# Order and hold points of the first transfers of a hybrid attention and convolution layer, with a replanned order of work

## The edit

The sync queue sends the constants first, then x0, and holds the angles of window 0, w_ukv and the identity until piece za0 has landed, the other angles until zc0, and x2 and the rest of the small inputs until za1, the last piece. x1 goes to the GpSimd queue behind w_uq, in two halves instead of four quarters, as x2 and x3 do. Two small tiles (idf, posk_i) get another place in memory, which lifts two waits of `za` in window 1. TensorE waits for Aabs before the first use of it. `plan` gets new arrival times, paces, REST and LIVE, so the order of the steps changes throughout.

```diff
--- before.py
+++ after.py
@@ -129,7 +129,7 @@
 
 
 PE, ACT, DVE, POOL = range(4)
-PACE = {PE: 0.93292, ACT: 0.89012, DVE: 0.92028, POOL: 1.1225}
+PACE = {PE: 0.93292, ACT: 0.90357, DVE: 0.91987, POOL: 1.1208}
 ADD = {DVE: 0.69}
 WORK = {"uk": [{DVE: 1.6, PE: 1.3}, {DVE: 0.4}],
         "trq": [{DVE: 1.15}, {DVE: 1.1}, {DVE: 1.2}, {ACT: 3}, {DVE: 0.35}],
@@ -329,8 +329,8 @@
         after(*[(("cv", m - 2, j), 3) for j in range(4)])
     elif kind == "za" and st == 0:
         after(last(("xs", m, 0)))
-    elif kind == "za" and st == 4 and m == 1:
-        after(last(("kvw", 0, 0)), last(("uk", 0, 0)))
+    elif kind == "za" and st == 4 and m == 2:
+        after(last(("kvw", 0, 0)))
     elif kind in ("cq", "q"):
         n = 5 * m + (0 if kind == "cq" else b + 1)
         if n >= 2:
@@ -462,18 +462,19 @@
         self.todo, self.live, self.yields, self.banks, self.now = list(items), live, yields, banks, []
 
 
-REST = {"xs": 0.098185, "uk": 2, "trq": 1, "kvw": 1, "cn": 0, "cv": 0, "q": -0.35129, "za": -0.076961,
-        "xkl": 6, "kvs": 4, "trk": 1, "kv": -0.04956, "end": 0.23011, "s": 0.29864, "e": 0.3, "k": -0.39436,
-        "v": 0, "epw": 0, "wc": 0.52264, "out": 0}
-LIVE = {"cv": (14, 3), "q": (2, 3), "za": (1, 0), "kv": (3, 3), "wc": (13, 2), "out": (5, 2)}
+REST = {"xs": 0.098185, "uk": 1, "trq": 0, "kvw": 1, "cn": 1, "cv": 0, "q": -0.35129, "za": -0.076961,
+        "xkl": 8, "kvs": 5, "trk": 1, "kv": -0.063031, "end": 0, "s": 0.29864, "e": 0, "k": -0.51427, "v": 0,
+        "epw": 0, "wc": 0.89752, "out": 0}
+LIVE = {"cv": (14, 4), "q": (2, 4), "za": (1, 0), "kv": (6, 3), "wc": (11, 3), "out": (5, 2)}
 LAG = 0.32051
 LOAD = 5.85663
 
 
-ARRIVES = ((("xs", 0, 0), 0, 6.0), (("trq", 0, 0), 0, 14.0), (("uk", 0, 0), 0, 18.0), (("za", 0, 0), 0, 18.0),
-           (("cq", 0, 0), 0, 22.0), (("q", 0, 0), 0, 26.5), (("cv", 0, 0), 0, 36.0), (("xs", 1, 0), 0, 33.0),
-           (("trq", 1, 0), 0, 40.0), (("kvw", 0, 0), 0, 46.0), (("cv", 0, 0), 2, 40.0), (("cv", 0, 0), 3, 43.5),
-           (("cv", 0, 2), 0, 50.5), (("cv", 0, 2), 2, 54.0), (("cv", 0, 2), 3, 57.5), (("za", 0, 2), 0, 61.0))
+ARRIVES = ((("xs", 0, 0), 0, 6.0), (("za", 0, 0), 0, 16.5), (("cq", 0, 0), 0, 20.0), (("q", 0, 0), 0, 23.5),
+           (("trq", 0, 0), 0, 22.0), (("uk", 0, 0), 0, 24.0), (("cv", 0, 0), 0, 31.0), (("xs", 1, 0), 0, 37.0),
+           (("cv", 0, 0), 2, 41.0), (("cv", 0, 0), 3, 44.5), (("cv", 0, 2), 0, 51.0), (("trq", 1, 0), 0, 54.0),
+           (("cv", 0, 2), 2, 55.0), (("cv", 0, 2), 3, 58.0), (("za", 0, 2), 0, 61.5), (("xs", 2, 0), 0, 71.0),
+           (("kvw", 0, 0), 0, 74.0))
 
 
 class Course:
@@ -486,7 +487,7 @@
     def loads(self, step, end):
 
         (kind, a, b), st = step
-        if kind == "xs" and st == (7 if a == 1 else STEPS["xs"] - 1) and 1 <= a < NM - 1:
+        if kind == "xs" and st == STEPS["xs"] - 1 and a == 2:
             self.land(("xs", a + 1, 0), end, 2 * LOAD)
         elif kind == "xkl":
             for G in ((0,), (1, 2))[st]:
@@ -606,6 +607,7 @@
 PIECES = {"za0": 448, "cq0": 0, "cc0": 1472, "cx0": 1984, "zc0": 2496, "cb0": 960, "cc1": 1728, "cx1": 2240,
           "zc1": 2752, "cb1": 1216, "za1": 704}
 LATE_PIECES = ("za0", "za1", "cc1", "cx1", "zc1", "cb1")
+X1_BEHIND = "cq0"
 VW = 130
 CONST = {}
 _n = 0
@@ -717,7 +719,7 @@
         return xo1 if m == 1 else xo
 
     def rows0_in(m, c):
-        return "xo%d" % c if m == 0 else ("xi%d" if m == 1 else "xo%d") % (c - c % 2)
+        return "xo%d" % c if m == 0 else ("xi%d" if m == 1 else "xo%d") % (c - c % 4)
 
     def angles(q):
         w = slice(0, 1) if q == 0 else slice(1, 4)
@@ -732,11 +734,11 @@
     wukv_f = A("wukv_f", [128, 4, 256], F32)
     wukv_g = A("wukv_g", [128, 4, 256], F32)
     xo1 = A("xo1", [128, 8, 520], F32)
+    idf = A("idf", [128, 128], F32)
+    posk_i = A("posk_i", [128, 64], I32)
+    assert pos[0] <= qreg + 28672
     pos[0] = qreg + 28672
     n0 = A("n0", [128, 1024], I32)
-    pos[0] = sreg + 4096
-    idf = A("idf", [128, 128], F32)
-    posk_i = A("posk_i", [128, 64], I32)
     pos[0] = sreg + 8192
     wkv_f = A("wkv_f", [128, 8, 192], F32)
 
@@ -863,10 +865,9 @@
                 for c in range(8):
                     sp.dma_start(out=xo[:, c, :], in_=D["x_ownT"][m, :, c, :]).then_inc(*dma("xo%d" % c, m))
                 return
-            for c in range(0, 8, 2):
-                if m >= 2:
-                    sp.wait_ge(*on("xh", 0 if m == 2 else 2, c + 1))
-                sp.dma_start(out=rows0(m)[:, c:c + 2, :], in_=D["x_ownT"][m, :, c:c + 2, :]).then_inc(
+            for c in (0, 4):
+                sp.wait_ge(*on("xh", 0 if m == 2 else 2, c + 3))
+                sp.dma_start(out=rows0(m)[:, c:c + 4, :], in_=D["x_ownT"][m, :, c:c + 4, :]).then_inc(
                     *dma(rows0_in(m, c), m))
 
         def load_angles(m):
@@ -885,21 +886,24 @@
                 sp.wait_ge(*on("fin", m - 1, 7))
             sp.dma_start(out=x1[:], in_=D["x_resT"][m]).then_inc(*dma("x1in", m))
 
+        sp.dma_start(out=cpp[:], in_=D["consts"]).then_inc(*dma("cpp"))
         load_xo(0)
-        sp.dma_start(out=cpp[:], in_=D["consts"]).then_inc(*dma("cpp"))
+        sp.wait_ge(*on("wp_za0"))
         load_angles(0)
         sp.dma_start(out=flat(wukv_f[:]), in_=D["w_ukv"]).then_inc(*dma("wukv"))
         sp.dma_start(out=idf[:], in_=D["ident"]).then_inc(*dma("idf"))
-        load_xo(1)
+        sp.wait_ge(*on("wp_zc0"))
         for m in range(1, NM):
             load_angles(m)
+        sp.wait_ge(*on("wp_za1"))
+        load_xo(2)
         sp.dma_start(out=posk_i[:], in_=D["pos_kv"]).then_inc(*dma("posk"))
         sp.dma_start(out=invf[:], in_=D["inv_freq"].partition_broadcast(128)).then_inc(*dma("invf"))
         sp.dma_start(out=g_kr_b[:], in_=D["g_k"][128:192].partition_broadcast(128)).then_inc(*dma("gkr"))
         sp.dma_start(out=wkv_f[:], in_=D["w_kvc"]).then_inc(*dma("wkv"))
         for (kind, a, b), st in order:
-            if kind == "xs" and st == 0 and 1 <= a < NM - 1:
-                load_xo(a + 1)
+            if kind == "xs" and st == 0 and a == 2:
+                load_xo(3)
             elif kind == "epw":
                 load_x1(0)
             elif kind == "pg" and st == 8:
@@ -1001,6 +1005,8 @@
                                     start=n == 0, stop=n == 1)
                 ins.then_inc(*sig("qs", a, b))
                 evacuated(pe, "qp", a, b)
+                if a == 0:
+                    pe.wait_ge(*on("Aabs", 0, 0))
                 pe.wait_ge(*on("qn", a, b))
                 pe.matmul(bank("qp", a, b)[:, :], lhsT=Aabs[:, b, :], rhs=qn[b % 2][:], start=True,
                           stop=True).then_inc(*sig("qpmm", a, b))
@@ -1476,9 +1482,7 @@
                 gated(xhs[a % 2][:, c, :], rows0(a)[:, c, :], const("g_in", c), rstd[:]).then_inc(*sig("xh", a, c))
             elif kind == "za" and st == 4:
                 dve.wait_ge(*on("eza", a, b))
-                if a == 1:
-                    dve.wait_ge(*on("posf"))
-                elif a == 2:
+                if a == 2:
                     dve.wait_ge(*on("w_kv"))
                 tt(sza[:, a, b, :], bank("za", a, b)[:, :], ez[place[("ez", a, 0, b)] - 8][:], ALU.mult).then_inc(
                     *sig("sza", a, b))
@@ -1702,6 +1706,10 @@
             pool.dma_start(out=w_own[name][:], in_=D["w_" + name]).then_inc(*dma("wp_" + name))
             if name == "cq0":
                 pool.dma_start(out=w_uq[:], in_=D["w_uqx"]).then_inc(*dma("w_uq"))
+            if name == X1_BEHIND:
+                for c in (0, 4):
+                    pool.dma_start(out=xo1[:, c:c + 4, :], in_=D["x_ownT"][1, :, c:c + 4, :]).then_inc(
+                        *dma(rows0_in(1, c), 1))
         pool.dma_start(out=idb[:], in_=D["ident"]).then_inc(*dma("idb"))
         pool.dma_start(out=maskb[:], in_=D["masks"]).then_inc(*dma("maskb"))
         for (kind, a, b), st in order:
```

## The program it belongs to

```python
def hybrid_layer(x, p_i, ...):
    h = rms_norm(x, g_in)
    c_q, c_kv, k_pe, z_a, cb, cc, cx, z_c = split(h @ w_in)      # widths 256 128 64 512 4x512
    q = (rms_norm(c_q, g_cq) @ w_uq)                             # 4 heads of 128 + 64 (rotary)
    k_nope, v = split(rms_norm(c_kv, g_ckv) @ w_ukv)             # k_pe shared by the heads
    q, k = rms_norm(q, g_q), rms_norm(k, g_k)                    # then rotary on the last 64
    o_attn = causal_block_attention(q, k, v)                     # softmax over up to 8192 keys
    y_attn = rms_norm(o_attn * silu(z_a), g_oa)
    u = causal_depthwise_conv(cc * cx, conv_w)                   # 3 taps
    y_conv = rms_norm(cb * u * silu(z_c), g_oc)
    x = x + concat([y_attn, y_conv]) @ w_o
    gate = sigmoid(rms_norm(x, g_pl) @ w_plg)
    return x + gate * (p_i @ w_pl)
```

## The kernel as it stood

| what | before |
|---|---|
| time, median of 3 runs (lowest to highest) | 921.75 us (920.87 to 922.62) |
| the profiled execution: its time, and the span of its slowest core | 922.34 us, 920.8 us |
| spans of the eight cores | 911.9 to 920.8 us |
| busy: PE, ACT, DVE, POOL | 846.1, 702.7, 419.7, 176.7 us |
| share of PE in the chain that ended last | 78% |
| moved by DMA, mean over the span | 58.38 MB, 63 GB/s |

### Profiler output for the unedited kernel

One profiled execution on the slowest core, in us unless ns is written; L12 is line 12 of the kernel. 1 busy time (PEld: TensorE's weight loads), 2 busy tenths in 40 slices (PEclk: granted clock), 3 DMA queues, 4 the chain that ended last, 5 costly groups with the idle time before them and its releaser, 6 DMA issues.

```text
span 920.8 us, 22089 instructions; the slowest of 8 cores (911.9 to 920.8 us)
## 1 busy us (share of the span) xinstructions
PE 846.1 (92%) x6796; PEld 518.3 (56%) x6796; DVE 419.7 (46%) x740; ACT 702.7 (76%) x1335; POOL 176.7 (19%) x282
## 2 busy tenths in 40 slices
PE   2699889999978899899999999999999999999987
PEld 0264454555856676577566666654555555666633
DVE  3389697867677747444112000125425335101066
ACT  3474958877466787877999999967867768999936
POOL 3000000000244667435322220120000100201200
PEclk9899999999989899999999999999999999999989
DMA  8992020043256425520293000000401423000002
GB/s 203 202 200 72 1 94 1 1 74 65 42 98 108 78 48 93 93 48 2 35 170 108 2 2 1 2 2 1 179 17 52 145 93 101 4 2 1 3 0 93
DMA packets 15231, 58.38 MB, mean 63 GB/s; under 512 B 2320, under 2 KB 2448, under 8 KB 12304
## 3 DMA queue, kind: packets, MB, share of 16 engines
q0 software_dynamic: 5328, 29.13, 18.5%
q1 hardware_dynamic: 9792, 27.83, 8.9%
HBM read 77.70 MB, written 8.39 MB: 93 GB/s over the span
## 4 chain that ended last, share of the span: by engine, by line
PE 78%; issue 6%; ACT 6%; DVE 5%; DMA 3%; POOL 1%; DVEq 0%; ACTq 0%; SPq 0%; POOLq 0%
PE bk L1075 13%; PE bk L1091 13%; PE bk L1077 12%; PE bk L928 10%; PE bk L1153 6%; PE bk L1126 5%; PE bk L939 5%; PE bk L1033 4%; PE bk L1034 2%; DMA wo_cq<-w_cq 2%; ACT pt L1343 2%; PE bk L1164 1%; PE bk L1047 1%; DMA xo<-x_ownT 1%; ACT sqk L1322 1%
## 5 line engine op out<-in xcount | busy, mean ns | idle before, releaser
L1343 ACT ACTIVATE pt<-bk,rstdk 128x512 bf16<-128x512 f32 (+3 forms) x640 | 366.6, 629 | 19.8 <-PE bk L1091 13.7
L1091 PE MATMUL bk<-Vp,pt 128*128 128x129 bf16 x2176 | 235.7, 220 | 3.4 <-ACT pt L1343 2.0
L1091 PEld LDWEIGHTS bk<-Vp,pt 128*128 128x128 bf16 x2176 | 170.8, 98 | 117.3 <-issue 11.7
L1075 PE MATMUL bk<-QpT,KcT 128*128 128x512 bf16 (+3 forms) x640 | 221.6, 347 | 6.2 <-ACT pt L1343 2.5
L1077 PE MATMUL bk<-QrT,KrT 128*128 128x512 bf16 (+3 forms) x640 | 222.0, 348 | 0.0
L1691 POOL TENSOR_TENSOR pt<-pt,maskb 128x256 bf16<-128x256 bf16 x128 | 86.5, 683 | 289.1 <-ACT pt L1343 283.9
L1627 DVE RECIPROCAL rsum<-bk 128x2 f32<-128x2 f32 x32 | 5.4, 169 | 209.0 <-PE bk L1091 208.9
L1075 PEld LDWEIGHTS bk<-QpT,KcT 128*128 128x128 bf16 x640 | 61.9, 97 | 33.9 <-issue 24.8
L1033 PE MATMUL bk<-w_kv,xk 128*128 128x192 bf16 x512 | 78.0, 249 | 3.0 <-ACT cst L1293 1.5
L1034 PE MATMUL bk<-xk 128*128 128x128 bf16 x512 | 76.6, 222 | 0.0
L1077 PEld LDWEIGHTS bk<-QrT,KrT 128*128 128x128 bf16 x640 | 62.0, 97 | 4.1
(11 more groups left out here) (182 smaller groups left out, 1325.7 us busy)
## 6 DMA issues: line engine op xcount, KB each, us to landing
xk<-x_kvT POOLq DMA_DIRECT2D x16, 1024.0 KB, 9.1
outT<-outst SPq DMA_DIRECT2D x32, 256.0 KB, 2.1
xo<-x_ownT SPq DMA_DIRECT2D x12, 520.0 KB, 18.0
x<-x_resT SPq DMA_DIRECT2D x3, 2048.0 KB, 9.0
xo<-x_ownT SPq DMA_DIRECT2D x8, 260.0 KB, 7.4
s_w_o<-w_o POOLq DMA_DIRECT2D x1, 2048.0 KB, 16.3
s_w_plg<-w_plg POOLq DMA_DIRECT2D x1, 2048.0 KB, 28.3
x1z<-x_resT SPq DMA_DIRECT2D x1, 1536.0 KB, 7.6
```

Source lines behind the costliest of these rows:

```text
L1075: pe.matmul(ps[:, c0:512], lhsT=KcT[:, kb * 128:(kb + 1) * 128], rhs=QpT[a][:, h, c0:512], start=True, stop=False)
L1091: ins = pe.matmul(bank(use, a, h)[:, 256 * (q % 2):256 * (q % 2) + 129], lhsT=pt[:, b % NPT, 128 * q:128 * q + 128], rhs=Vp[:, kb, 0:129], ...
L1343: act.activation(out=pt[:, b % NPT, c0:512], in_=bank("S", a, b)[:, c0:512], func=AF.Exp, scale=rstdk[:, kb, h:h + 1], bias=0.0).then_inc( ...
```

## Measured

The kernel needs nearly the same time, 0.2% less.

| | before | after |
|---|---|---|
| time, median of 20 runs each (lowest); the 3 runs shown above are among the 20 | 922.32 us (920.05) | 920.75 us (918.92) |
| ratio, 95% interval | | 0.998, 0.9973 to 0.9986 |
| the same comparison a second time, for an experiment below | | 0.999, 0.9979 to 1.0 |
| the profiled execution: its time, and the span of its slowest core | 922.34 us, 920.8 us | 920.93 us, 919.4 us |
| busy: PE, ACT, DVE, POOL | 846.1, 702.7, 419.7, 176.7 us | 838.4, 701.1, 422.1, 181.1 us |

The change makes the kernel faster by 0.1 to 0.2%, 1 to 2 us, where 3.2 us were forecast; the interval of the first comparison leaves out 1, that of the second reaches it. In the lines shown here the numbers of `after` are 4 to 6 higher than those of before.

What follows compares the result with a forecast made beforehand. The prediction took the kernel as bound by its first transfers up to 75 us. Its terms, -3 - 1.5 + 0.5 + 0.8 = -3.2 us, gave 918.5 us, 8 times in 10 between 914.0 and 923.5.

Steps and rivals of the forecast that it cites:

- the sooner weights: At the first transfers, with x1 moved behind w_uq, w_za and w_cq land about 3 us sooner, on the path: -3 us.
- The filled wait for cqn: With w_cc ready earlier, the new order fills part of TensorE's 4.7 us wait before cqn: -1.5 us.
- Given back until 75 us: VectorE is full from 60 to 70 us and x1 itself comes later: +0.5 us.
- Later stages: After 200 us only the replanned order acts, 3 us either way, put at zero; head start lost there: +0.8 us.
- The slower outcome: Keys and first attention tiles wait, 2.5% more idle from 200 to 400 us, 5 us: about 924.5 us; chance of slower 0.19.

## Review

### Why the prediction was wrong

The forecast was 918.5 us, 3.2 us faster, by -3 (w_za and w_cq land sooner) - 1.5 (TensorE's wait for cqn filled) + 0.5 (given back until 75 us) + 0.8 (lost after 200 us). The time came at 920.75 us, 1.6 us faster in the medians, inside the range of 914.0 to 923.5 us and on the forecast side; as ratios it is 0.2% in the first comparison and 0.1% in the second, against 0.35%. That the direction came true is in part luck: the term that carried it, the sooner weights, brought nothing that can be measured.

**Main cause.** The earlier arrival of the two weights was almost wholly eaten by three transfers that the change holds until w_za has landed: the angles of window 0, w_ukv (512 KB) and the 64 KB identity for the transpose of w_uk. TensorE starts with w_za 5.0 us sooner (17.8 against 22.8 us, median of the cores) and with w_cq 7.0 us sooner, and then stands 6.7 to 12.0 us, by core, for the identity. On the slowest core that is issued at 19.0 us and lands at 39.1 us, while VectorE has cqn ready at 37.6 us; the product that reads it starts at 40.25 us, behind the transpose. In the median the first product with w_uq starts 2.0 us sooner (38.7 against 40.7 us). With the old transfers under the new order of work it starts at 38.8 us, so even these 2.0 us are the order's. With the first hold alone taken away it starts at 34.5 us, and the kernel takes 0.9962 of the time before (0.995 to 0.9974), beside 0.999 (0.9979 to 1.0) for the change on the same chip: 2.2 us of difference in the medians and 2.6 us by the ratios, about what the forecast missed. The identity is not alone in this. Sent ahead of the hold by itself it brought 0.6 us at the first product and nothing at the end (0.9983, 0.9971 to 0.9995), as TensorE then stood 7.9 us, on the slowest core, for w_ukv, which VectorE scales behind the held angles.

What is left, 1 to 2 us, is no more than the new order may give by itself: with the old transfers it took 0.9991 of the time before (0.9979 to 1.0003).

**The step that failed** is the 3 us of w_za and w_cq, "and this lies on the path". They came sooner by more than 3 us, but the path no longer ran through them. Under the new order the new transfers brought 0.1 us at the first product with w_uq, and under the old one they cost 4.0 us at the end. The estimate of 3 us for x1 alone was fair: without the first hold, w_za and w_cq start 2.1 and 4.5 us sooner than before. The diff showed the hold ahead of the angles, w_ukv and the identity, and the prediction looked only at what the pieces gain from it. It should have asked who reads what is held and when: in TensorE's order the transpose stood ahead of every product with w_uq.

**The filled wait for cqn, 1.5 us.** The wait of 4.7 us did vanish, but into the wait for the identity. What there is of this gain is the new order's, 1.9 us at the first product with w_uq under the old transfers (38.8 against 40.7 us), and w_cc has no part in it. On one core of each, about half of it comes from the sum of squares of cq, which starts 0.4 us ahead of the transpose and not 0.4 us behind it. The other half comes from the steps between it and that product, which take 4.3 us and not 5.1: ScalarE's load of a table, 1.28 us, stands ahead of rq in the kernel before and behind it in the new order. The new transfers need this order: under the old one they make the kernel slower, 1.0042 (1.0025 to 1.0058), since the sum of squares itself then waits for the identity.

**Given back until 75 us, 0.5 us.** More was given back, and by the new order, not by the later x1. By 50 us TensorE has started 100 matmuls on the slowest core, against 86 in the kernel before; by 75 us the median of the cores is 227 against 252, and 226 with the old transfers under the new order. In the new order TensorE stands 4.1 us for QpT near 70 us, ahead of which VectorE does 5 us of steps on the angles of the other windows; in the old one, which has these steps about 4 us earlier, it stands 2.05 us for ez. Beside the longer stop the granted clock is lower too, 0.66 over 70 to 80 us, where it was 0.83.

**Later stages, 0.8 us lost.** Between kernels of the same order the lead at the restart near 72 us came through to the end: without the hold, 1.5 us more of it than in the change and 2.2 to 2.6 us at the end; new transfers under the old order, 4.4 us later and 4.0 us. So nothing of a lead is seen to be lost. But the change had no lead over the kernel before to lose. As far as the matmuls started tell, it makes its gain behind 75 us, where the prediction put zero for the new order: the median of the cores is 227 against 252 at 75 us, 921 against 925 at 200 us and 6692 against 6685 at 884 us. The new order with the old transfers runs the same way (226, 919, 6695). How many of these matmuls are worth how much time, and which wait ends later for it, stays open. The slower outcome, more idle time from 200 to 400 us, came in part: on the slowest core TensorE idles 25.0 us there against 21.8, but starts 1810 matmuls against 1808, at a granted clock of 0.98 against 0.96. The prediction priced this outcome at 924.5 us; its own 5 us against a gain of 3 make 923.75 us.

The strongest rival is that VectorE and the later stages set the end whatever happens before. It falls with the kernel without the hold, whose end moved by 2.2 to 2.6 us. In part it is right: of the 4.2 us which that kernel gains at the first w_uq, 1.5 us are left at the restart near 72 us; on four cores TensorE waits 1.8 to 3.0 us in between for w_cc and w_cx, which had been no wait in the change's profile.

A hold on one queue also doesn't give what it lets out later a free way. The Trainium skill, "DMA: Bandwidth & Descriptors", section "Issuing engines are not separate DMA queues", states that transfers started by the sync and GpSimd engines run on the same 16 DMA engines and interleave. The trace agrees: the identity, on the sync queue, took 20.1 us to land while the GpSimd queue still held ten pieces of w_in, w_uq and x1, and 6.7 us in the kernel in which it was sent ahead of them.

### What to carry to other kernels

Before a transfer is held to make room for another, find its first reader in each engine's order and compare the time when it will now land with the time when that engine gets there; TensorE stood up to 12.0 us here for a tile of 64 KB, and 10.2 us in the kernel before for a piece of 1 MB. If the order of work is planned from assumed arrival times, read the real landings from the trace again after each change of the transfers: the new order was planned with w_ukv and the identity 4 us behind w_cq (24.0 and 20.0 us in ARRIVES), and the identity landed 18 us behind it. And when transfers and order change together, time each half alone: here the transfers alone made the kernel 4 us slower, the order alone 0.9991 of its time, and the pair 0.998 and 0.999. Across two orders, compare the work done by a time and not the start of a step that looks alike: the change restarted TensorE 0.6 us sooner near 72 us, and had 25 matmuls fewer started by 75 us.

### What the runs showed of the hardware

The same transfer of 64 KB, the identity, took 10.0 us in the kernel before, issued at 8.1 us behind x0, the angles and w_ukv; 6.7 us when issued at 6.2 us, right behind x0; and 20.1 us when issued at 19.0 us, with the pieces already queued on the other queue. Nothing in the prediction allowed for a delay of that size. The larger w_ukv (512 KB), issued 0.7 us ahead of it, landed in 16.2 us.

The wait for the identity has a second price. TensorE's granted clock is 0.55 over 30 to 40 us, in which it works 0.63 us, and 0.77 over the ten after; from 35 to 40 us it is 0.50, its lower level, 1.2 GHz. The four transposes of 128 columns took 1.09 us there and 0.60 us in the kernel before, at a granted clock of 1.00 in a stretch of which it worked 7.66 us of ten. The Trainium skill, "TensorE: Matmul & The Clock Gate", Part 1, says that the clock is set by how busy the array has been recently, and this trace agrees. The kernel before had its dip too, 0.66 over 40 to 50 us behind its wait for cqn, so the clock sets the two kernels less apart than the wait does.
